# Two late modulation buffers traded for a seventeenth slot of the weight ring, fetched when the projections end

**Profile.** One profiled execution on the slowest core, in us unless ns is written; L12 is line 12 of the kernel. 1 busy time (PEld: TensorE's weight loads), 2 busy tenths in 40 slices (PEclk: granted clock), 3 DMA queues, 4 the chain that ended last, 5 costly groups with the idle time before them and its releaser, 6 DMA issues.

```text
span 992.7 us, 12577 instructions; the slowest of 8 cores (983.2 to 992.7 us)
## 1 busy us (share of the span) xinstructions
PE 868.5 (87%) x4540; PEld 461.5 (46%) x4540; DVE 349.5 (35%) x484; ACT 191.1 (19%) x321; POOL 118.9 (12%) x211
## 2 busy tenths in 40 slices
PE   3588899989898998999989997999999999977664
PEld 0254566647566776477867223333333333322211
DVE  0132335996765867487777103000000000000002
ACT  0131322431121312434322001121111111100100
POOL 0000002112221221020010000121122121100000
PEclk9988999999998998998999997999999999999998
DMA  8999998969999999996799999999999999999994
GB/s 257 328 339 332 326 332 253 330 229 319 328 331 323 332 318 330 332 292 231 249 326 312 277 345 341 330 335 343 337 333 339 343 328 340 344 337 331 340 348 173
DMA packets 60247, 313.01 MB, mean 315 GB/s; under 512 B 7224, under 2 KB 7904, under 8 KB 36308
## 3 DMA queue, kind: packets, MB, share of 16 engines
q1 hardware_dynamic: 41674, 244.95, 74.2%
q0 software_dynamic: 18432, 67.12, 20.6%
q10 hardware_dynamic: 80, 0.13, 0.0%
HBM read 311.55 MB, written 0.57 MB: 314 GB/s over the span
## 4 chain that ended last, share of the span: by engine, by line
PE 40%; DMA 33%; SPq 14%; DVE 7%; issue 4%; ACT 2%; DVEq 0%; POOL 0%; POOLq 0%; ACTq 0%
SPq L591 14%; DMA dve_w<-ada 13%; PE ps L2001 11%; DMA wada<-ada 8%; DMA ring<-stream 7%; PE ps L1924 5%; DMA wv<-w_v 3%; PE ps L1941 3%; PE ps L1544 2%; DVE dve_acc L1110 2%; PE ps L1553 2%; DMA raw<-z_w 2%; PE ps L1908 2%; PE ps L1760 1%; PE ps L1542 1%
## 5 line engine op out<-in xcount | busy, mean ns | idle before, releaser
L2001 PE MATMUL ps<-ring,x 128*64 128x512 f32 x704 | 163.4, 604 | 1.7 <-DMA ring<-stream 1.7
L1110 DVE SCALAR_TENSOR_TENSOR dve_acc<-dve_w,cT_s,dve_acc 128x1024 f32<-128x1024 f32 x90 | 115.4, 1283 | 62.4 <-DMA dve_w<-ada 59.4
L2047 PE MATMUL ps<-ring,h_all 128*64 128x512 f32 x352 | 84.5, 601 | 33.6 <-DMA ring<-stream 33.6
L2001 PEld LDWEIGHTS ps<-ring,x 128*64 128x64 f32 x704 | 46.8, 137 | 99.1 <-issue 98.3
L1504 DVE TENSOR_TENSOR res_f<-ps,gain_f 128x1024 f32<-128x1024 f32 x1 | 1.2, 1225 | 260.2 <-PE ps L2099 260.2
L698 POOL DMA_DIRECT2D dve_w<-ada x96 | 50.8, 530 | 324.5 <-DVE dve_acc L1110 151.6
L1553 PE MATMUL ps<-wada,cpad 128*32 128x512 f32 x256 | 41.9, 732 | 39.7 <-DMA wada<-ada 39.7
L2047 PEld LDWEIGHTS ps<-ring,h_all 128*64 128x64 f32 x352 | 24.5, 136 | 90.3 <-issue 90.3
L1079 DVE TENSOR_TENSOR w_lo<-raw,w_hi 128x1024 fp32r<-128x1024 f32 x22 | 26.9, 1222 | 100.1 <-ACT w_hi L773 99.8
L1578 PE MATMUL ps<-hT_hi,w_hi 128*128 128x256 f32 x112 | 34.3, 306 | 15.3 <-DVE w_lo L1079 15.3
L1924 PE MATMUL ps<-ring,x 128*32 128x512 f32 x352 | 47.1, 607 | 0.0
(11 more groups left out here) (289 smaller groups left out, 1316.9 us busy)
## 6 DMA issues: line engine op xcount, KB each, us to landing
ring<-stream SPq DMA_DIRECT2D x147, 1024.0 KB, 29.4
dve_w<-ada POOLq DMA_DIRECT2D x96, 512.0 KB, 13.2
wada<-ada SPq DMA_DIRECT2D x32, 1024.0 KB, 14.8
raw<-z_w SPq DMA_DIRECT2D x54, 512.0 KB, 10.0
late_w<-ada POOLq DMA_DIRECT2D x32, 512.0 KB, 8.8
wv<-w_v SPq DMA_DIRECT2D x16, 512.0 KB, 10.2
xT_s<-xT SPq DMA_DIRECT2D x4, 1536.0 KB, 19.3
xnat_s<-xnat SPq DMA_DIRECT2D x16, 384.0 KB, 11.1
```

Of the source, the lines that this page charges most:

```text
L1110: nc.vector.scalar_tensor_tensor(acc[:], w[:], cT[:, k:k + 1], acc[:], ALU.mult, ALU.add)\
L2001: mm = nc.tensor.matmul(ps[r * OWN:(r + 1) * OWN, bank, :], x1[:, k + e, NT - OWN:], w[:, e * 512:(e + 1) * 512], start=first and e < 2, s ...
L2047: mm = nc.tensor.matmul(ps[r * OWN:(r + 1) * OWN, c, :], h_all[:, x, :], w[:, cols.start + r * step:cols.stop + r * step], start=(x == 0), ...
```

**Old kernel.**

- median of 3 runs: 993.38 us (993.19 to 1008.02)
- profiled execution: 994.32 us, span of its slowest core 992.7 us
- spans of the cores: 983.2 to 992.7 us
- PE busy: 868.5 us (87%)
- DVE busy: 349.5 us (35%)
- ACT busy: 191.1 us (19%)
- POOL busy: 118.9 us (12%)
- moved by DMA: 313.01 MB, mean 315 GB/s
- `ring<-stream` transfers: 147 of 1024 KB, median 29.4 us from issue to landing
- `late_w<-ada` transfers: 32 of 512 KB, median 8.8 us from issue to landing

**Computes.**

```python
D_MODEL, SEQ, CTX_LEN, D_FF = 2048, 512, 256, 5632

mod = (silu(c) @ w_ada + b_ada).reshape(N_MOD, D_MODEL)          # N_MOD = 6
...
y, yc = token_mixer(modulate(x, mod, 0), modulate(xc, mod_c, 0), ...)   # ends in  concat(heads) @ w_out
x = layer_norm(ALPHA * x + mod[..., 2, :] * y, ln1_g, ln1_b)
f = conv_ffn(modulate(x, mod, 3), w_up, ffn_conv_w, ffn_conv_b, w_down)
x = layer_norm(ALPHA * x + mod[..., 5, :] * f, ln2_g, ln2_b)

def conv_ffn(h, w_up, conv_w, conv_b, w_down):
    gu = h @ w_up
    gate = dwconv_centred(gu[..., :D_FF], conv_w, conv_b)
    return (silu(gate) * gu[..., D_FF:]) @ w_down
```

**Change tried.** The late buffers shrink from five to three: those at -12 and -8 KB go, and the places at 36, -4 and 80 KB stay. The one at 80 KB is, as before, not used for the 15 tiles of the token sums, so these have two buffers where they had four. The 8 KB per partition at -12 KB become slot 5 of the ring, now of 17 slots. Its unit is fetched right behind unit 4, when VectorE has done with the 96 tiles that come before the late ones; every later first fill moves up by one number and keeps its place and its wait. The slot takes over a semaphore that the projection's weights used before (`raw_in[0]`), so its waits start from that count (`RING_BASE`).

```diff
--- before.py
+++ after.py
@@ -174,15 +174,15 @@
 LATE_TILES, LATE_AFTER, LATE_HEADS, LATE_SUMS = [1, 1, 0, 0, 0], 9, [2, 2, 2, 0], 15
 LATE_FRONT = sum(LATE_TILES) + LATE_AFTER + sum(LATE_HEADS)
 assert LATE_FRONT + LATE_SUMS == LATE
-LATE_KB = [-12, -8, 36, -4, 80]
-
-LATE_IN = [1, 4, 2, 3, 0]
+LATE_KB = [36, -4, 80]
+
+LATE_IN = [2, 3, 0]
 
 
 def late_slots():
     slots, last = [], [-1] * len(LATE_KB)
     for m in range(LATE):
-        free = range(len(LATE_KB) if m < LATE_FRONT else 4)
+        free = range(len(LATE_KB) if m < LATE_FRONT else 2)
         s = min(free, key=lambda i: last[i])
         slots.append((s, last[s], sum(x[0] == s for x in slots)))
         last[s] = m
@@ -217,18 +217,20 @@
 STREAM += [("down2", f, c) for c in range(2) for f in range(FC - 2 * DOWN_SPLIT, FC, 2)]
 STREAM += [("down1", FC - 1, 1)]
 NW = len(STREAM)
-SLOTS = [4, 12, 20, 28, 152, 116.75, 132.75, 140.75, 160, 168, 84, 92, 100, 108, 44, 124.75]
+SLOTS = [4, 12, 20, 28, 152, -12, 116.75, 132.75, 140.75, 160, 168, 84, 92, 100, 108, 44, 124.75]
 NSLOT = len(SLOTS)
 SLOT_OF = [n % NSLOT for n in range(NW)]
 
 SLOT_FILL = [n // NSLOT + 1 for n in range(NW)]
 GATE0 = KT
 DOWN0 = KT + 8 * (D_FF // 512)
+
+RING_BASE = [8] * 4 + [sum(raw_slot(n) == 0 for n in range(NU))] + [0] * (NSLOT - 5)
 CT = D_FF // 512
 
 
 
-STREAM_BESIDE = {9: 2, 10: 15, 11: 15}
+STREAM_BESIDE = {10: 2, 11: 15, 12: 15}
 HALO = 32
 
 
@@ -460,7 +462,7 @@
     wv_in = [sem(f"wv_in{s}") for s in range(3)]
     var_ready, std_ready, hid_ready, hid_turned, ym_ready = (sem(x) for x in ("var_ready", "std_ready", "hid_ready",
                                                                              "hid_turned", "ym_ready"))
-    ring_in = ada_in + [sem(f"ring_in{s}") for s in range(4, NSLOT)]
+    ring_in = ada_in + raw_in[:1] + [sem(f"ring_in{s}") for s in range(5, NSLOT)]
     unit_done, bank_done = sem("unit_done"), sem("bank_done")
     rows_in, spread_done, spread_kept = (sem(x) for x in ("rows_in", "spread_done", "spread_kept"))
     fold_in, ln1_in, ln2_in, consts_ready = (sem(x) for x in ("fold_in", "ln1_in", "ln2_in", "consts_ready"))
@@ -569,23 +571,23 @@
             def fetch_stream(n):
                 if n >= NSLOT:
                     sp.wait_ge(unit_done, n - NSLOT + 1)
-                elif n == 4:
+                elif n in (4, 5):
                     sp.wait_ge(dve_ada_done, IN_STREAM * KT)
-                elif n == 5:
+                elif n == 6:
                     sp.wait_ge(ctx_done, 2 * KVK)
-                elif n in (6, 7):
-                    sp.wait_ge(q_done, n - 3)
-                    sp.wait_ge(k_done, n - 3)
-                elif n in (8, 9):
+                elif n in (7, 8):
+                    sp.wait_ge(q_done, n - 4)
+                    sp.wait_ge(k_done, n - 4)
+                elif n in (9, 10):
                     sp.wait_ge(w_turned, ML_HEADS)
                     sp.wait_ge(dve_summed, IN_STREAM)
-                elif n in (10, 11):
+                elif n in (11, 12):
                     sp.wait_ge(y_done, 2)
-                elif n in (12, 13, 14):
+                elif n in (13, 14, 15):
                     sp.wait_ge(g_done, KT)
-                    if n == 13:
+                    if n == 14:
                         sp.wait_ge(wv_used, KT - 1)
-                elif n == 15:
+                elif n == 16:
                     sp.wait_ge(v_done, 1)
                 row, cols = (n, slice(0, D)) if n < NW - 2 else (NW - 2, slice((n - NW + 2) * D // 2, (n - NW + 3) * D // 2))
                 sp.dma_start(ring[SLOT_OF[n]][:, 0:cols.stop - cols.start], io["stream"][row, :, cols])\
@@ -623,16 +625,17 @@
                 fetch_xnat(k)
             sp.wait_ge(dve_ada_done, IN_STREAM * KT)
             fetch_stream(4)
+            fetch_stream(5)
             sp.wait_ge(scores_done, len(TILES))
             for dst, row in [(gain_rows, 0), (shift_rows, 1)]:
                 sp.dma_start(dst[:], io["ln"][row].rearrange("(a m) -> a m", m=512)).then_inc(ln1_in, 16)
-            fetch_stream(5)
+            fetch_stream(6)
             sp.wait_ge(row_ready, IN_STREAM + 1)
             sp.dma_start(mod_d[1], mod_row[1][:]).then_inc(row_sent, 16)
             sp.dma_start(mod_d[2], mod_row[0][:]).then_inc(row_sent, 16)
             fetch_wv(0)
             fetch_wv(1)
-            for n in range(6, 9):
+            for n in range(7, 10):
                 fetch_stream(n)
             for k in range(2, KT):
                 if k + 2 < KT:
@@ -645,11 +648,11 @@
             sp.wait_ge(g_done, KT)
             sp.wait_ge(dve_ada_done, ADA_PARTS * KT)
             sp.dma_start(res[:], io["x_own"]).then_inc(fold_in, 16)
-            for n in (12, 14, 13):
+            for n in (13, 15, 14):
                 fetch_stream(n)
             for dst, name in [(fold, "fold"), (valid, "valid"), (spread, "spread")]:
                 sp.dma_start(dst[:], io[name]).then_inc(fold_in, 16)
-            fetch_stream(15)
+            fetch_stream(16)
             sp.wait_ge(row_sent, 48)
             sp.wait_ge(consts_ready, 1)
             for r in range(2):
@@ -702,7 +705,7 @@
                 slot, former, _ = LATE_SLOT[m]
                 if former >= 0:
                     pool.wait_ge(dve_ada_done, IN_STREAM * KT + former + 1)
-                elif slot > 1:
+                else:
                     pool.wait_ge(split_done, NS)
                 if former < 0:
                     pool.wait_ge(dve_ada_done, max(range(LATE_IN[slot], IN_STREAM * KT, ADA_SLOTS)) + 1)
@@ -1916,7 +1919,7 @@
             values(KT - 1)
 
             def ring_wait(n):
-                pe.wait_ge(ring_in[SLOT_OF[n]], 16 * (SLOT_FILL[n] + (8 if SLOT_OF[n] < 4 else 0)))
+                pe.wait_ge(ring_in[SLOT_OF[n]], 16 * (SLOT_FILL[n] + RING_BASE[SLOT_OF[n]]))
 
             def halo_part(bank, stationary, w, first, last):
```

**Outcome.** New time over old: 1.0154, so slower.

The changed kernel takes 1008.97 us as the median of 4 runs (1006.27 to 1014.34). Its time is 1.0154 of the time before, with a 95% interval of 1.012 to 1.0187: some 15 us slower, where 2 us were forecast, and above the range, which ended at 1001 us.

What follows compares the result with a forecast made beforehand. The prediction took the kernel, where the change acts, to be bound by what its DMA engines deliver. It summed -1.5 (layer norm) + 2 (burst) + 2 (sums), or about 2 us slower: 995.5 us, range 990.5 to 1001.

Steps and rivals of the forecast that it cites:

- The two moves of 1 MB cancel, and what counts is idle DMA time: Ring slot moves 1 MB out of the streamed part, fewer late buffers move 1 MB into the sums; only idle-time changes remain.
- this hole: Stretch before the token sums with DMA engines 54% busy; the prediction said the change does not fill it.
- Up to 1.5 us gained at the layer norm: At the layer norm, a ring deeper by one lets DMA engines run on through the stall, saving up to 1.5 us.
- The burst costs 2 us more: Nine late tiles on VectorE, 423.1 to 436.5 us, with three loaded instead of five: 2 us more.
- 6 us for a buffer's turn-round: In the burst, a late buffer was taken to turn round in about 6 us, supporting the 2 us estimate.
- The burst did not hide behind TensorE: Strongest other side: burst hides behind TensorE and two buffers suffice in the sums; up to 3 us gained, 990.5 us.
- The sums cost about 2 us in all: In the token sums, two buffers make VectorE's steps 4.7 us instead of 4.40; with slack counted, 2 us or so.
- the prediction's own formula: In the sums, a refill has two steps less 1.28 us multiplication and about 0.6 us to issue; landing 7.5 us gives 4.7.
- slack "already in" the step: In the sums, slack already in the step was counted in reaching 2 us or so in all.
- a window at 99%: In the token sums, DMA engines were read as busy 99% of the time, so bound by what they deliver.

**Why the prediction was right in its direction and wrong in its size.**

The main cause: two late buffers fewer make VectorE wait for its late weight tiles, in the burst behind the softmax and in the token sums, and the DMA engines stand idle meanwhile. With nothing but the buffers cut, three up to the sums and two in them, the kernel took 1.0192 of the time before (1.0145 to 1.024), which covers the whole loss of the change, 1.0154 (1.012 to 1.0187). VectorE's wait for these tiles rose from 1.4 to 28.7 us on the slowest core, and the idle DMA time between 420 us and the end of the value sums from 15.4 to 27.3 us as the mean of eight cores, 11.9 us where that point moved by 14.0.

- **"The two moves of 1 MB cancel, and what counts is idle DMA time": held for the bytes, but one part of the idle time was left out.** The changed kernel moves the same 313.01 MB, and its MLP streams at 336 GB/s against 338. But the late megabyte had been loaded between the burst and the sums, where the engines had idle time to spare. Without it that stretch kept its length and carried 8.1 MB instead of 9.4, and its idle time rose from 10.1 to 13.9 us (mean of eight cores); the prediction said only that this hole is not filled, and put nothing in the sum for its growth. The extra ring unit bought nothing visible: a ring of 17 slots with all five late buffers kept took 1.0006 of the time before (0.9985 to 1.0026).
- **"Up to 1.5 us gained at the layer norm": the reason failed.** In the changed kernel the stretch behind the value sums was 1.7 us shorter (442.6 against 444.3 us, mean of eight cores), but the idle time at the layer norm rose, from 1.9 to 3.8 us. With all five late buffers kept, a ring of 17 did bring it down, from 1.9 to 1.1 us; with a ring of 16 and two buffers in the sums it rose to 4.2, so the rise comes with the missing buffers and not with the ring. What shortened the stretch is then not that the ring ran on through the stall; that 1 MB less was left to stream, 3.1 us at 338 GB/s, with that idle time set against it, would fit, but it was not tried by itself.
- **"The burst costs 2 us more": wrong, it cost 7.1.** Nine late tiles in a row behind the softmax took 14.6 us with five loaded, and 21.7 with three. The six missing tiles come in two rounds of three, and each round holds the landing, the multiplication of 1.28 us and about 0.6 us to the next issue. On the slowest core the first refill, issued at 421.97 us, was used at 431.04, and the second round's, issued at 432.88, at 438.41: 9.1 and 5.5 us from issue to use, where the prediction added 2 us to the old length without adding the rounds up. Its 6 us for a buffer's turn-round is also what the landing alone took in the kernel before (median 6.2 us from 420 to 440 us); with use and issue it is 8.1. Two such rounds and three more multiplications make an estimate of some 20 us. With only this stretch short of buffers (three up to the sums, four in them) the kernel took 1.0085 of the time before (1.0053 to 1.0117). The burst did not hide behind TensorE, which waited 2.1 to 5.7 us over the cores for the first `expo` behind it.
- **"The sums cost about 2 us in all": wrong, they cost 9.3, and this is the term that was most mis-sized.** The mechanism and the landing were right: with two buffers a refill must land within two steps less 1.9 us, and medians of 7.2 to 8.0 us were measured over the cores, where 7.5 were estimated. By the prediction's own formula that is a step of 4.7 us. Two things made a small cost of it. It started from 4.40 us, the distance of one pair of multiplications, where the mean over 14 steps and eight cores was 4.23; from there 4.7 us is 6.6 us over 14 steps, and from 4.40 over thirteen only 3.9. And it took about half of that off for slack "already in" the step; but a measured distance holds its slack, so nothing was left to take off. Measured were 4.86 us a step, 8.8 us over 14. A part of what is above the formula's 6.6 us came with the last two tiles: before, all late tiles were issued by 527.3 us; with two buffers the last two of them fall behind two 1 MB ring units, and VectorE waited 5.3 us for one on the slowest core. With these units moved behind the sums a step was 4.55 us, but the time hardly moved (1.0135 of before, 1.009 to 1.0181); the rest grew by 3.4 us, which fits the 2 MB that were then moved later. With two buffers in the sums alone, and five up to them, the kernel took 1.0148 of the time before (1.0099 to 1.0197).
- **The limit changed kind.** The prediction had read the sums as bound by bytes, from a window at 99%. Over the whole stretch before, the DMA engines were 94% busy, and TensorE 66.4 us of 71, with 4.0 us of waiting for weights. With two buffers the share fell to 0.86, and TensorE waited 13.4 us for results of VectorE, which waited for its late tiles: turn-round now set the step. The changed kernel also moves 1.4 MB more in the sums, but bytes alone do not make the loss: with three buffers there, which puts one late tile more into the sums, the time was 1.0002 of before (0.9986 to 1.0019). A refill then has 10.8 us and landed in 10.2 at most on the four cores that kept a granted clock above 0.96. A kernel that moves the whole megabyte without such waits was not tried.
- **The delays add up.** The heads between the two stretches took 37.6 us, before 38.1, so they made up hardly any of the burst's 7.1 us, and the sums lost their 9.3 on top.

Two places of the Trainium skill bear on the landing. "DMA: Bandwidth & Descriptors", in its section on the anatomy of one DMA on the SWDGE (gpsimd) path, puts one transfer at about 2.0 us plus its bytes over 436 GB/s, which for 512 KB is an estimate of 3.2 us. The traces have 3.7 us as the shortest landing of a late tile, and medians of 7.2 to 9.1 us in the sums of the kernels before and after, where other queues were busy, so here that formula is a floor. The same page, in the section "Issuing engines are not separate DMA queues", says that transfers of all issuing engines interleave on the same 16 DMA engines. The traces agree: GpSimd's last late tiles landed in 9.6 to 10.8 us beside SyncE's two ring units, and in 3.7 to 4.8 us without them.

What stays open: the two single cuts, 0.85% and 1.48%, add up to more than the 1.92% of both together, within their intervals. In the runs in which every core kept a mean granted clock of 0.95 or more they are some 0.7% and 0.8% against 1.7% (seven runs, one and three, so this is a rough estimate). The stretches of the traces are 7.1 us and 9.2 us apart, 6.6 and 8.3 us together. Whether the extra slot gives back 1 or 2 us in the changed kernel is below what these runs resolve.

**What to carry to other kernels.**

Size a prefetch ring by its turn-round: multiply the time of a step by the number of buffers, take off the use and the issue, and compare it with the landing under the load of that stage. If the landing is longer, the engine waits in each step; if even the longest landing is shorter, a further buffer gives nothing. Here three buffers left 10.8 us for landings of up to 10.2 and were as good as four, and two left 6.6 us for a median of 7.6 and cost 1.5% (1.0 to 2.0%). Where a kernel is bound by its bytes, a megabyte fetched early pays only if the DMA engines would have been idle at that time; ask also whether the bytes that give way for it had been loaded in idle time, and count the idle time that the trade makes elsewhere (here 11.9 us up to a point that moved by 14.0). Add up the rounds of a burst one by one. And a step time read from a trace has its slack in it already.

**What the runs showed of the hardware that was not expected.**

In these traces the landing time of a 512 KB tile depended more on SyncE's transfers than on the other late tiles: on the slowest cores its median in the token sums was 8.8 us with four buffers and 7.6 with two, and for the last tiles 4.1 us without two 1 MB transfers of SyncE's queue beside them, where it was 10.2 with them. Slower requests did not bring their own cure: the median landing shorter by 1.2 us on the slowest cores went with a step longer by 0.63 us as the mean of eight.
